# One square over two PSUM banks in the output stage of a two-layer diffusion backbone

### What is the reference?

```python
def rms_norm(x, g):
    xf = x.astype(jnp.float32)
    y = xf * lax.rsqrt(jnp.mean(xf * xf, axis=-1, keepdims=True) + EPS)
    return (y * g.astype(jnp.float32)).astype(x.dtype)
...
y, yc = token_mixer(h, hc, w_in[l], ...)                        # ends in z @ w_out
x = x + gt1 * rms_norm(y, g_post_mix[l])
h = rms_norm(x, g_pre_ffn[l]) * (1.0 + sc2) + sh2
x = x + gt2 * rms_norm(conv_ffn(h, w_up[l], w_ffn_dw[l], w_down[l]), g_post_ffn[l])
```

### Which lines change?

ScalarE now squares both halves with one activation of 1024 columns that reads the two neighbouring banks and writes 1024 neighbouring columns of one scratch tensor, with one accumulator. It waits for both halves of y and for both halves of the scratch. VectorE's addition of two sums is gone. The scratch tiles become slices of one tensor. The scheduler is told of one step of 1024 columns in the place of two of 512 and of an addition.

```diff
     def post(l, u, i, w, yb, final, y, t1, normed):
-        for hf in range(2):
-            yield "ACT", [y[hf], hold("tmp", t1[hf]), ("gb", l, w)]
-            step("psq", ("ACT", act(512, 0.11), ("psq", u, hf)), u=u, hf=hf, yb=yb, y=y[hf], t1=t1[hf], t_free=take("tmp", t1[hf], "res", u, hf))
-        yield "DVE", [("psq", u, 1)]
-        step("pss", ("DVE", 0.11, ("pss", u)), u=u)
-        yield "DVE", [("pss", u)]
+        yield "ACT", [y[0], y[1], hold("tmp", t1[0]), hold("tmp", t1[1]), ("gb", l, w)]
+        t_free = [take("tmp", t1[hf], "res", u, hf) for hf in range(2)]
+        step("psq", ("ACT", act(1024, 0.11), ("psq", u)), u=u, yb=yb, y=y, t1=t1, t_free=t_free)
+        yield "DVE", [("psq", u)]
         step("pms", ("DVE", 0.11, ("pms", u)), u=u)
...
-        TMP = [sb("TMP%d" % i, [128, 512], F32) for i in range(6)]
+        TMPS = sb("TMPS", [128, 3072], F32)
+        TMP = [TMPS[:, 512 * i:512 * i + 512] for i in range(6)]
...
-            def psq(u, hf, yb, y, t1, t_free):
-                free(t_free)
-                w.wait_ge(*after(*y))
-                run(TMP[t1][:, :], psf[yb + hf][:, :], AF.Square, accum=stat(16 + 4 * (u % 4) + hf)).then_inc(*mark("psq", u, hf))
+            def psq(u, yb, y, t1, t_free):
+                for hf in range(2):
+                    free(t_free[hf])
+                    w.wait_ge(*after(*y[hf]))
+                run(TMPS[:, 512 * t1[0]:512 * t1[0] + 1024], PS[:, 512 * yb:512 * yb + 1024], AF.Square,
+                    accum=stat(16 + 4 * (u % 4))).then_inc(*mark("psq", u))
...
-            def pss(u):
-                sc = 16 + 4 * (u % 4)
-                w.wait_ge(*after("psq", u, 1))
-                tt(stat(sc + 2), stat(sc), stat(sc + 1), ALU.add).then_inc(*mark("pss", u))
-
             def pms(u):
                 sc = 16 + 4 * (u % 4)
-                w.wait_ge(*after("pss", u))
-                ts(stat(sc + 2), stat(sc + 2), 1.0 / D, ALU.mult, EPS, ALU.add).then_inc(*mark("pms", u))
+                w.wait_ge(*after("psq", u))
+                ts(stat(sc + 2), stat(sc), 1.0 / D, ALU.mult, EPS, ALU.add).then_inc(*mark("pms", u))
```

More of the change, by code:

```diff
@@ L1071, in emit @@
         TN = [t_[:, :] for t_ in TMPB] + [XN[:, 3, 0:512]]
-        SQ = [t_[:, :] for t_ in TMPB] + [None] + [TMP[4 + i // 2][:].bitcast(BF16)[:, (i % 2) * 512:(i % 2 + 1) * 512] for i in range(4)]
+        SQ = [t_[:, :] for t_ in TMPB]
         abv = [t_[:].rearrange("p (a b k) -> p a b k", a=4, b=2) for t_ in ABS]
@@ L1664, in dve_program @@
                      "hb": hb_, "mu": mu, "cen": cen, "nrm": nrm, "aff": aff, "zc": zc, "hd": hd, "gsq": gsq, "gmul": gmul, "short3": short3, "shortz": shortz,
-                     "den": den, "rec": rec, "av": av, "zms": zms, "zsc": zsc, "zev": zev, "pss": pss, "pms": pms, "post": post, "tap1": tap1, "tap2": tap2})
+                     "den": den, "rec": rec, "av": av, "zms": zms, "zsc": zsc, "zev": zev, "pms": pms, "post": post, "tap1": tap1, "tap2": tap2})
         def pool_program(pool):
```

### What did one profiled run look like?

One profiled execution on the slowest core, in us unless ns is written; L12 is line 12 of the kernel. 1 busy time (PEld: TensorE's weight loads), 2 busy tenths in 40 slices (PEclk: granted clock), 3 DMA queues, 4 the chain that ended last, 5 costly groups with the idle time before them and its releaser, 6 DMA issues.

```text
span 1839.9 us, 35504 instructions; the slowest of 8 cores (1826.7 to 1839.9 us)
## 1 busy us (share of the span) xinstructions
PE 1657.6 (90%) x11696; PEld 891.8 (48%) x11696; DVE 1097.2 (60%) x2160; ACT 955.5 (52%) x1754; POOL 627.2 (34%) x633
## 2 busy tenths in 40 slices
PE   1796998877999999999999898988789999999997
PEld 1453544444555544555544444444345555445543
DVE  1342555577888932799922235557669885168941
ACT  2531667776765533555523426688756553135521
POOL 2130312434544333333333222123344343343423
PEclk9898998888999999999999999999979999999999
DMA  9748777876486532334222444722238673344512
GB/s 193 169 74 148 126 157 148 179 168 161 115 166 122 92 91 94 95 67 70 46 81 92 92 92 91 151 83 93 93 103 168 111 112 70 115 112 83 90 48 80
DMA packets 63922, 204.33 MB, mean 111 GB/s; under 512 B 7424, under 2 KB 19328, under 8 KB 62208
## 3 DMA queue, kind: packets, MB, share of 16 engines
q0 software_dynamic: 27072, 103.96, 34.1%
q1 hardware_dynamic: 36672, 98.11, 16.5%
HBM read 268.03 MB, written 37.97 MB: 166 GB/s over the span
## 4 chain that ended last, share of the span: by engine, by line
PE 78%; DVE 5%; DMA 5%; ACT 5%; issue 4%; POOL 2%; SPq 0%; DVEq 0%; POOLq 0%; ACTq 0%
PE psf L1095 76%; DVE BIG L1428 3%; DMA XT<-x 2%; ACT TMP L1271 2%; PE psf L1117 2%; ACT BIG L1271 1%; DMA BIG<-u 1%; DMA BIG<-wada 1%; ACT HT L1271 1%; POOL STAT L1675 1%; DVE TMP L1428 1%; ACT XN L1271 0%; DMA u<-BIG 0%; PE psf L1217 0%; DVE XN L1420 0%
## 5 line engine op out<-in xcount | busy, mean ns | idle before, releaser
L1095 PE MATMUL psf<-HT,BIG 128*128 128x386 bf16 (+5 forms) x4960 | 899.4, 341 | 11.0 <-DVE XN L1420 3.2
L1095 PE MATMUL psf<-BIG 128*128 128x512 bf16 (+7 forms) x4392 | 624.8, 326 | 57.4 <-ACT BIG L1271 27.1
L1095 PEld LDWEIGHTS psf<-HT,BIG 128*128 128x128 bf16 x4960 | 481.2, 98 | 396.9 <-issue 21.3
L1428 DVE SCALAR_TENSOR_TENSOR BIG<-psf,VEC,BIG 128x448 f32<-128x448 f32 (+4 forms) x968 | 583.3, 626 | 57.8 <-ACT BIG L1271 20.6
L1095 PEld LDWEIGHTS psf<-BIG 128*128 128x128 bf16 (+2 forms) x4392 | 291.8, 100 | 381.0 <-issue 140.4
L1271 ACT ACTIVATE BIG<-psf,VEC 128x384 f32<-128x384 f32 (+2 forms) x484 | 284.3, 589 | 271.0 <-PE psf L1095 268.7
L1271 ACT ACTIVATE TMP<-psf 128x512 f32<-128x512 f32 (+1 forms) x164 | 97.0, 592 | 361.6 <-PE psf L1095 357.4
L1675 POOL TENSOR_TENSOR STAT<-STAT,NHALF 128x1 f32<-128x1 f32 x138 | 86.5, 628 | 482.8 <-DVE STAT L1425 481.6
L1771 POOL TENSOR_TENSOR BIG<-BIG 128x1152 bf16<-128x1152 bf16 (+1 forms) x88 | 197.3, 2242 | 153.4 <-DVE BIG L1428 153.2
L1271 ACT ACTIVATE BIG<-psf 128x512 bf16<-128x512 f32 (+4 forms) x371 | 200.6, 593 | 68.0 <-PE psf L1095 53.9
L1747 POOL TENSOR_TENSOR XT<-XT,TMP 128x512 f32<-128x512 f32 x136 | 172.8, 1290 | 54.9 <-DVE TMP L1428 54.7
(11 more groups left out here) (82 smaller groups left out, 919.5 us busy)
## 6 DMA issues: line engine op xcount, KB each, us to landing
BIG<-wup POOLq DMA_DIRECT2D x88, 512.0 KB, 5.6
xs_scratch<-XT SPq DMA_DIRECT2D x52, 512.0 KB, 3.2
XT<-xs_scratch SPq DMA_DIRECT2D x51, 512.0 KB, 3.5
BIG<-wada POOLq DMA_DIRECT2D x40, 512.0 KB, 8.2
XT<-x SPq DMA_DIRECT2D x32, 512.0 KB, 6.6
BIG<-win POOLq DMA_DIRECT2D x28, 512.0 KB, 6.4
BIG<-wdn POOLq DMA_DIRECT2D x22, 512.0 KB, 6.4
BIG<-u SPq DMA_DIRECT2D x32, 270.0 KB, 6.0
```

Of the source, the lines that this page charges most:

```text
L1095: return pe.matmul(out, lhsT, rhs, start=start, stop=stop, skip_group_check=True)
L1428: return dve.scalar_tensor_tensor(out=out, in0=in0, scalar=s, in1=in1, op0=op0, op1=op1)
```

### How long did it take before?

| what | value |
|---|---|
| time, median of 3 (lowest to highest) | 1846.47 us (1842.56 to 2012.15) |
| the profiled execution's own time | 1841.79 us |
| span of the profiled core | 1839.9 us (all cores 1826.7 to 1839.9) |
| granted TensorE clock, cores | 0.960 to 0.967 |
| PE busy | 1657.6 us (90%) |
| VectorE (DVE) busy | 1097.2 us (60%) |
| ScalarE (ACT) busy | 955.5 us (52%) |
| GpSimd (POOL) busy | 627.2 us (34%) |
| chain that ended last | PE 78%, DVE 5%, DMA 5%, ACT 5%, issue 4%, POOL 2% |

### What was predicted before the run?

The prediction took TensorE to bound the kernel where the change acts. Longer norms and lighter ScalarE and VectorE summed to -2 to +3 us, with some 10 us scatter either way: 1845 us, range 1831 to 1859.

### Faster or slower?

New time over old: 1.0211, so slower.

The kernel with the wide square takes 1883.44 us (median) beside 1843.23 us for the kernel before on the same chip: a ratio of 1.0211, 95% interval 1.0200 to 1.0223, so it is 40 us slower. The profiled core 2 spans 1878.9 us. In some executions some cores of a die show a lower granted clock than the others and take longer; times and ratios are from the executions with little or none of that.

What follows compares the result with a forecast made beforehand.

Steps and rivals of the forecast that it cites:

- TensorE bounds the kernel where the change acts: Around the tile norms: matmuls are 76% of the chain that ended last, and squares and additions waited for TensorE.
- after the down products a tile's norm is hidden: Two pairs of banks alternate there, so the 0.18 us per tile shows only at the last tile, +0.2 us.
- the tile's norm gets 0.18 us longer: From square's start to scaling in each tile: 1.06 us, plus 0.45 for the longer square, minus 0.27 for the addition: 1.24 us.
- the longer norm costs at most 6 us: In the mixers' tails, with one pair of banks: 34 tiles at 0.18 us each, at most 6 us.
- a lighter ScalarE and VectorE give part of it back: In the mixers' tails: up to 34 x 0.3 = 10 us back if these two engines were the limit throughout.
- a scatter of some 10 us either way: In the mixed stages: the scheduler's new order moves the time by some 10 us, faster or slower.
- The strongest way to slower: At the 34 tail tiles: ScalarE stalls 1 us each, its square placed ahead of other steps, 1880 us; slower had 3%.

### Why was the prediction wrong?

**The main cause.** The kernel became 40 us slower (1843.2 to 1883.4 us) because the static scheduler, told of one long square in the place of two squares and an addition, laid out the work in another order, on all engines, and this order is worse in layer 0's mixer, where several stages are mixed. With the old squares and addition put back into that new order the kernel took 1887.5 us (before: 1845.8 us), and with all instructions of the kernel before, but the addition no longer a step that the scheduler knows of, 1887.8 us (before: 1844.5 us). In the new order the last of the next layer's modulation weights was loaded at 475.8 us and not at 427.3 us, the feed-forward's first up weights in the same buffers at 489.8 us and not at 434.6 us, and TensorE, without up products to fill its gaps, was busy 30.0 of the 50 us from 440 to 490 us and not 45.3, at a mean granted clock of 0.67 and not 0.95. 35 of the 41 us on the profiled core are lost before the first down product. That the order costs the time is shown; how much of it goes by way of the late weights is not. With the modulation blocks ranked earlier and the wide square kept, the up weights came at 439.5 us and only 17 of the 40 us came back (median of cores 0 to 3: 1858.4 us, 1875.6 in the changed kernel, 1835.2 before).

Point by point:

- *TensorE bounds the kernel where the change acts, and after the down products a tile's norm is hidden.* The second half is right: from the first product of gate and value in layer 1 to the end of the span, which takes in 16 tiles' down norms, before and after take the same 470.9 us. The first half rests on TensorE's 76% of the chain, which is a share of the whole span; in the chain of the kernel before between 290 and 540 us, layer 0's tail, its products have 52%, and issue, loads and short steps of the other engines most of the rest.
- *The square takes about 1.05 us, the tile's norm gets 0.18 us longer.* Right: 1.02 us, and 1.22 us from the square's start to the scaling beside 1.06 us. The Trainium skill (VectorE: DVE Perf Modes, the section on the TRN2 errata) states 172 cycles and one for each element at 1.2 GHz for ScalarE from PSUM; an estimate from it is 1.00 us for 1024 columns and 0.57 us for 512, and this trace has 1.02 and 0.60 us, so it agrees within 0.03 us.
- *In the tails (the output products of the two mixers) the longer norm costs at most 6 us, and a lighter ScalarE and VectorE give part of it back: -2 to +3 us.* Too low. With the wide square alone in the old order the kernel took 1855.7 us beside 1845.8 us, ratio 1.0059 (1.0025 to 1.0094), so in that order the instruction costs 10 us, in about equal parts in layer 0's mixer, between the mixers and in layer 1's. Why is not settled: TensorE waited 3.4 us longer for ScalarE's exponentials in the first tail and 2.8 us in the second, while other waits got shorter. The 2% that ScalarE's squares and scratch (TMP) have in the chain were read as too little to matter, but 2% of 1840 us is 37 us. In the new order the wide square costs nothing over the old ones that these runs can tell (ratio 1.0211 beside 1.0224). The Trainium skill (Perfetto Trace Analysis, Optimizing Scalar/DVE Operations) says that grouping operations can help where the engine is saturated, and that where it is not, but causes bubbles elsewhere, breaking instructions up may complete work sooner. By that rule no gain is to be expected from the merge on a ScalarE busy 52% of the span, and the 10 us lost in the old order agree with it.
- *The scheduler's new order adds a scatter of some 10 us either way.* This is the step that failed, and it failed by a factor of four: the order alone is worth 41.7 us (1887.5 - 1845.8). The 10 us came from no row. The page and the trace of before could not price it, but they showed what it hangs on: an up product mixed in among the tail's steps from 450 us on, and short chains of steps on every engine. In its place the runs showed 40 us, all on the slow side.
- *The strongest way to slower is the scheduler's order, at 1880 us, with ScalarE standing at the wide square for the second half.* Its time was close to the 1883.4 us measured, and slower as a whole was given a chance of 3% only. That the numbers are so close is luck, as its mechanism is not needed for the loss: with the squares and their waits as before and only the addition's step gone, the time was 1887.8 us. Nor did such waits grow in the changed kernel: where ScalarE reads a product into its scratch, it waited for TensorE 32.4 us before and 27.9 us after in the stretch from 290 to 520 us of core 2:

```profile
ACT TMP L1271 <- PE psf L1095: 32.4, 31, 4.4
```

```profile
ACT TMPS L1270 <- PE psf L1094: 27.9, 15, 6.6
```

  In the kernel without the addition's step they were 44.7 us, so longer waits of this kind can be part of a worse order, but they do not come from the wide square.

- *The scatter goes "either way".* The order of before was an uncommonly good one. Moving the rank of the next layer's modulation blocks from 0.027 to 0.05 with all instructions kept gave 1888.0 us in its profiled execution, and of the five kernels in which the scheduler was given other input, none came back to 1845 us. Ranks such as 0.027 look like the pick of many; where an order is that, any other is likely to be worse, so the scatter should have been put on the slow side. This is an inference from five kernels and the look of the constants.

### What carries over to other kernels?

Where a scheduler places the instructions, a change of two small steps is two changes: what the instructions cost, which rows can price, and a new order of everything around them, which they can't. Emit the new instructions in the old order once, and the old ones in the new order once; two runs tell them apart. And if the scheduler has constants that suit the order of before, the new order may lose until they are chosen again: here one of them gave 17 of 40 us back. Loads into shared buffers (here up weights behind modulation weights) are a place to look at first, since they decide which work can fill the gaps; that they are the cause was not shown.

### What did the runs show that was not expected?

One square for two saves ScalarE busy time, but no time on a chain where only latency counts: the readout of the accumulator takes 0.19 us after either, the second 512 columns cost 0.42 us (1.02 - 0.60), and the addition with its hand-over gives back only 0.27 us (1829.73 - 1829.46), so the chain gets longer by 0.16 us (1.22 - 1.06).

How far the time follows from the order alone was not expected either: five kernels with the same two squares and addition for each tile, in five orders, span 1838 to 1880 us on core 2.
